# Norm gains folded into the rows of w_out, and the lower halves of w_out moved from GpSimd to VectorE

**Trace summary.** How to read it: one execution, slowest core, us unless ns; L and a number is a source line. 1 busy time by engine, 2 the same in 40 slices (tenths; PEclk the granted TensorE clock), 3 DMA queues, 4 the chain that set the end, 5 groups by cost and what they waited for, 6 DMA issues and landing times.

```text
span 1240.6 us, 15170 instructions
## 1 busy us (share of the span) xinstructions
PE 1095.8 (88%) x5344; PEld 898.1 (72%) x5345; DVE 830.5 (67%) x774; ACT 666.7 (54%) x803; POOL 381.6 (31%) x455
## 2 busy tenths in 40 slices
PE   5999999979988899930799999999999999999940
PEld 4888888847876678830588888888888888888830
DVE  5423146665775544357469889899888988998926
ACT  5222122133775433230467878787878787887720
POOL 4038049920375343063012222122212221223110
PEclk9999999986998999965799999999999999999975
DMA  7211110030010101150499999999999999999729
GB/s 282 79 52 44 50 51 1 4 133 18 17 35 18 35 18 63 58 220 3 160 349 376 371 391 400 378 408 385 399 403 381 387 394 370 371 367 383 287 85 398
DMA packets 66571, 267.37 MB, mean 216 GB/s; under 512 B 15072, under 2 KB 15712, under 8 KB 49632
## 3 DMA queue, kind: packets, MB, share of 16 engines
q1 hardware_dynamic: 55584, 245.82, 51.8%
q0 software_dynamic: 9792, 16.80, 3.6%
q10 hardware_dynamic: 1152, 4.19, 0.8%
HBM read 259.96 MB, written 25.69 MB: 230 GB/s over the span
## 4 chain that ended last, share of the span: by engine, by line
PE 81%; DVE 8%; POOL 4%; ACT 2%; DMA 2%; issue 2%; POOLq 0%; SPq 0%; ACTq 0%; DVEq 0%
PE ps L1532 12%; PE ps L1534 12%; PE ps L1533 12%; PE ps L1684 10%; PE ps L1406 7%; PE ps L1689 5%; PE ps L1416 5%; PE ps L1418 5%; PE ps L1417 5%; PE ps L1497 4%; PE ps L1527 2%; POOL rp L575 1%; POOL inv L537 1%; PE ps L1621 1%; DVE h L1397 1%
## 5 line engine op out<-in xcount | busy, mean ns | idle before, releaser
L722 ACT ACTIVATE ew_hi<-ew_raw 128x2048 fp32r<-128x2048 f32 x198 | 374.2, 1914 | 74.2 <-DMA ew_raw<-in_expert_w_up 49.3
L1327 DVE TENSOR_TENSOR ew_lo<-ew_raw,ew_hi 128x2048 fp32r<-128x2048 f32 x128 | 287.6, 2288 | 33.8 <-ACT ew_hi L722 33.1
L1532 PE MATMUL ps<-ew_hi,xT_hi 128*128 128x512 f32 x528 | 210.7, 399 | 7.2 <-DVE ew_lo L1327 4.8
L1534 PE MATMUL ps<-ew_hi,xT_lo 128*128 128x512 f32 x528 | 207.3, 393 | 0.0
L1533 PE MATMUL ps<-ew_lo,xT_hi 128*128 128x512 f32 x528 | 207.2, 392 | 0.0
L1334 DVE TENSOR_TENSOR ew_lo<-ew_raw,ew_hi 128x2048 fp32r<-128x2048 f32 x65 | 147.8, 2290 | 19.8 <-ACT ew_hi L722 19.3
L661 POOL COPY idx<-slots 128x1 int32 (+1 forms) x33 | 38.3, 1161 | 295.0 <-ACT y L722 295.0
L1416 PE MATMUL ps<-w_hi,hn_lo 128*128 128x512 f32 x320 | 125.6, 393 | 0.8 <-DVE w_lo L1023 0.8
L1417 PE MATMUL ps<-w_lo,hn_hi 128*128 128x512 f32 x320 | 125.0, 391 | 0.0
L1418 PE MATMUL ps<-w_hi,hn_hi 128*128 128x512 f32 x320 | 124.8, 390 | 0.0
L1532 PEld LDWEIGHTS ps<-ew_hi,xT_hi 128*128 128x128 f32 x528 | 100.2, 190 | 27.8 <-issue 5.0
(11 more groups left out here) (255 smaller groups left out, 1906.7 us busy)
## 6 DMA issues: line engine op xcount, KB each, us to landing
ew_raw<-in_expert_w_gate SPq DMA_DIRECT2D x66, 1024.0 KB, 7.8
ew_raw<-in_expert_w_up SPq DMA_DIRECT2D x66, 1024.0 KB, 8.9
ew_raw<-in_expert_w_down SPq DMA_DIRECT2D x66, 1024.0 KB, 7.2
w_raw<-in_w_in SPq DMA_DIRECT2D x40, 256.0 KB, 2.7
yin<-expert_rows SPq DMA_DIRECT2D x8, 1024.0 KB, 12.2
xin<-in_x SPq DMA_DIRECT2D x8, 512.0 KB, 8.2
wo_raw<-in_w_out SPq DMA_DIRECT2D x1, 4096.0 KB, 12.9
h<-in_x SPq DMA_DIRECT2D x8, 512.0 KB, 3.4
```

The costliest lines, as they stand in the source:

```text
L722: return nc.scalar.activation(dst, src, ACT.Copy)
L1327: dve.tensor_tensor(ew_lo[:, c, :], ew_raw[:, c, :], ew_hi[:, c, :].bitcast(F32), ALU.subtract)\
L1532: pe.matmul(dst, hi, w_hi, start=first, stop=False)
L1534: return pe.matmul(dst, lo, w_hi, start=False, stop=last)
```

**Starting point.**

- time, median of 3: 1246.05 us (1242.09 to 1246.37)
- the profiled execution: 1242.34 us, span 1240.6 us
- TensorE busy: 1095.8 us (88%), mean granted clock 0.939
- VectorE, ScalarE, GpSimd busy: 830.5, 666.7, 381.6 us
- 310 to 370 us: TensorE busy: 58.1 of 60 us, clock 1.00
- 370 to 390 us: TensorE busy: 13.8 of 20 us, clock 0.85
- 390 to 450 us: TensorE busy: 53.5 of 60 us, clock 0.98 to 1.00

**Task.**

```python
att = diff_attention(q, k, v, lam)
att = rms_norm(att, diff_out_norm_g[l]) * (1.0 - lambda_init)      # gain vector of 128, the same for 4 heads
...
sg = spatial_gating(su, sv, sgu_ln_g[l], sgu_ln_b[l], sgu_w[l], sgu_b[l])
sg = rms_norm(sg.reshape(B, S, SGU_GROUPS, SGU_GROUP_WIDTH), sgu_out_norm_g[l]).reshape(B, S, SGU_WIDTH)
mix = jnp.concatenate([att, sg], axis=-1)                          # 1024 columns
h = h + mix @ w_out[l]                                             # w_out 1024 x 1024, float32
```

**Patch.** The gain vectors are loaded as columns, one value a partition (five columns: one for the attention heads, four for the gating groups), since the columns of `mix` are the rows of `w_out`. ScalarE's copy that makes the upper half of a slice multiplies by this column. The lower half becomes raw * gain - upper, and is made by VectorE in its own loop over the units, behind `head_out(u - 2)`; GpSimd's function for it goes. GpSimd's norm of a block is one 128x512 multiplication instead of two.

```diff
--- before.py
+++ after.py
@@ -116,8 +116,7 @@
         at_ln = at_const[0]
         lng = const("lng", [P, WB], F32)
         lnb = const("lnb", [P, WB], F32)
-        gsgu = const("gsgu", [P, WB], F32)
-        gatt = const("gatt", [P, P], F32)
+        gmixed = const("gmixed", [P, 1 + G], F32)
         gq = const("gq", [P, DH], F32)
         gk = const("gk", [P, DH], F32)
         lam4 = const("lam4", [P, 4, DH], F32)
@@ -355,8 +354,8 @@
             return m.rearrange("p (k q) -> p q k", k=KD)
 
         SMALL = [(lng[:, :], sgu_ln_g.broadcast_to([P, WB])), (lnb[:, :], sgu_ln_b.broadcast_to([P, WB])),
-                 (gsgu[:, :], sgu_out_norm_g.rearrange("l g d -> l (g d)").broadcast_to([P, WB])),
-                 (gatt[:, :], diff_out_norm_g.broadcast_to([P, P])),
+                 (gmixed[:, 0:1], diff_out_norm_g.rearrange("l d -> d l")),
+                 (gmixed[:, 1:], sgu_out_norm_g[0].rearrange("g d -> d g")),
                  (gq[:, :], q_norm_g.broadcast_to([P, DH])), (gk[:, :], k_norm_g.broadcast_to([P, DH])),
                  (lam4[:, 0, :], lambda_q1.broadcast_to([P, DH])), (lam4[:, 1, :], lambda_q2.broadcast_to([P, DH])),
                  (lam4[:, 2, :], lambda_k1.broadcast_to([P, DH])), (lam4[:, 3, :], lambda_k2.broadcast_to([P, DH])),
@@ -398,6 +397,11 @@
         def one_bank(u):
 
             return UNITS[u][0] < 4
+
+        def gain_of(kk):
+
+            column = max(0, kk - H + 1)
+            return gmixed[:, column:column + 1]
 
         def score_slot(u, m):
 
@@ -545,7 +549,7 @@
                                pattern=[[0, G], [-1, P]], channel_multiplier=1).then_inc(ws_masked, 1)
 
             pool.tensor_scalar(gq[:, :], gq[:, :], DH ** -0.5, None, ALU.mult).then_inc(consts_done, 1)
-            pool.tensor_scalar(gatt[:, :], gatt[:, :], 1.0 - LAMBDA_INIT, None, ALU.mult).then_inc(consts_done, 1)
+            pool.tensor_scalar(gmixed[:, 0:1], gmixed[:, 0:1], 1.0 - LAMBDA_INIT, None, ALU.mult).then_inc(consts_done, 1)
             pool.wait_ge(consts_done, 2)
 
 
@@ -589,12 +593,6 @@
             rotate(2 * T - 1)
 
 
-            def lower_out_weights(kk):
-
-                pool.wait_ge(wo_hi_done, kk + 1)
-                pool.tensor_tensor(wo_lo[:, kk, :], wo_raw[:, kk, :], wo_hi[kk][:, :].bitcast(F32), ALU.subtract)\
-                    .then_inc(wo_lo_done, 1)
-
             def normalise(i):
 
                 m, t = normed[i]
@@ -603,16 +601,10 @@
                 pool.wait_ge(sums_done, 2 * T + H * (i + 1))
                 rstd(r, sums[:, i % 2, 0:H], P).then_inc(inv_done, 1)
                 pool.wait_ge(inv_done, 2 * T + i + 1)
-                link(pool.tensor_tensor(mt, mt, r.unsqueeze(2).broadcast_to([P, H, P]), ALU.mult))
-                if m is su:
-                    pool.tensor_tensor(su[:, t, :], su[:, t, :], gsgu[:, :], ALU.mult).then_inc(sg_done, 1)
-                else:
-                    pool.tensor_tensor(mt, mt, gatt[:, :].unsqueeze(1).broadcast_to([P, H, P]), ALU.mult)\
-                        .then_inc(att_done, 1)
+                pool.tensor_tensor(mt, mt, r.unsqueeze(2).broadcast_to([P, H, P]), ALU.mult)\
+                    .then_inc(sg_done if m is su else att_done, 1)
 
             for u in range(H * T + 1):
-                for kk in out_weights_at.get(u, ()):
-                    lower_out_weights(kk)
                 if u in norm_at:
                     normalise(list(norm_at).index(u))
 
@@ -827,7 +819,7 @@
                     act.wait_ge(a_turned, done_groups(BIG - 2 if kk == 4 else BIG - 1))
                 else:
                     act.wait_ge(o_ready, BIG)
-                copy(wo_hi[kk][:, :], wo_raw[:, kk, :]).then_inc(wo_hi_done, 1)
+                nc.scalar.activation(wo_hi[kk][:, :], wo_raw[:, kk, :], ACT.Copy, scale=gain_of(kk)).then_inc(wo_hi_done, 1)
 
             exponentials(0, 0)
             exponentials(0, 1)
@@ -1152,6 +1144,13 @@
                 dve.tensor_scalar(att[:, t, P * hd:P * hd + P], bank(7)[:, 0:P], linv[:, u, 0:1], None, ALU.mult)\
                     .then_inc(o_done, 1)
 
+            def lower_out_weights(kk):
+
+                dve.wait_ge(wo_hi_done, kk + 1)
+                dve.scalar_tensor_tensor(out=wo_lo[:, kk, :], in0=wo_raw[:, kk, :], scalar=gain_of(kk),
+                                         in1=wo_hi[kk][:, :].bitcast(F32), op0=ALU.mult, op1=ALU.subtract)\
+                    .then_inc(wo_lo_done, 1)
+
             def lower_part(t, part):
 
                 dve.wait_ge(half_hi_done, 2 * t + part + 1)
@@ -1177,6 +1176,8 @@
                     maximum(u + 2, 0)
                 if u >= 2:
                     head_out(u - 2)
+                for kk in out_weights_at.get(u, ()):
+                    lower_out_weights(kk)
                 if part_turned(u):
                     lower_part(*part_turned(u))
                 if u >= FIRST_OUT and out_step(u)[1] % 2:
```

**Forecast.** TensorE was taken to bound attention until about 365 us, then the hand-over between VectorE, ScalarE and TensorE. 6.9 + 2.3 + 2 - 4 made about +7 us, +8 with a lower clock: 1254 us, range 1246 to 1262.

**Outcome.** Run time went up by 1.5%.

The changed kernel took 1263.28 us (median of 4 runs, 1260.22 to 1264.11) against 1244.07 us for the kernel before: a ratio of 1.0146, 95% interval 1.0122 to 1.017. That is 19 us slower, where 8 us slower was forecast. The profiled execution took 1264.11 us with a span of 1262.3 us; granted clock 0.921 against 0.939.

A forecast was written before the change was run, and what follows sets the result against it.

The forecast's parts named there:

- VectorE would wait for ScalarE's upper half in units 4, 8 and 12: Attention units 4, 8 and 12: VectorE waits for ScalarE, leaving TensorE idle about 2.3 us each time, 6.9 us for three.
- a lower clock behind the new gaps: Behind TensorE's new gaps: a little for a lower clock, taking the sum from about +7 to +8 us.
- units 14 to 17 would about cancel out: Units 14 to 17: about 2.3 us and some 2 us added, against 4 us back with GpSimd quieter.
- new waits and work of 4.3 us: About 2.3 us more in unit 16, and some 2 us for lower halves in units 14, 15 and 17, less slack.
- 4 us of relief from GpSimd: VectorE's short operations, stretched while GpSimd worked: some 3 us come back, perhaps 1 us more in later units.
- The 2.3 us forecast for unit 16: Unit 16: two slices wait for ScalarE until 380.5 us, the combination ends near 383.3, about 2.3 us more.
- the factor in ScalarE's copy costs nothing: ScalarE's copy making the upper half of w_out: multiplying by the gain there should cost nothing.
- The other side: From 365 to 450 us: GpSimd's stretching costs more than seen and waits hide in slack, then 1239 us; faster 0.06.

**Why the prediction was right in its direction and wrong in its size.**

The main cause: the lower half of w_out stands in VectorE's ordered queue at a point where ScalarE's upper half is not ready. VectorE waits about 2.3 us (2.55, 2.30 and 2.16), holds back the combined weights of the next unit, and TensorE, which bounds units 4 to 14, stands idle three times for 2.1 us and runs at the half clock behind each gap. Letting VectorE make the same lower halves one unit later took the time from 1263.3 to 1239.2 us, with the same operations.

1. **That VectorE would wait for ScalarE's upper half in units 4, 8 and 12, and that TensorE would idle 2.3 us for each, 6.9 us in all: right, the exact sum in part by luck.** In the trace the gaps are 2.09, 2.11 and 2.03 us, 6.2 us together. With the gaps filled by other work for TensorE, so that only the lateness was left, units 4 to 14 took 55.25 us against 48.3 before: 6.9 us. Some 0.7 us of this is there without any wait, for with the lower halves one unit later the same units took 49.0 us.

2. **That a lower clock behind the new gaps would cost about 1 us: the step that failed.** It was called "a little". In the trace the granted clock of units 4 to 8, 8 to 12 and 12 to 14 is 0.87, 0.75 and 0.75 instead of 1.00; a score matmul of 0.50 us takes 0.79. Filling the gaps with 18 transposes of the identity each brought the clock back to 1.00 and shortened these units from 67.0 to 55.25 us, though VectorE's combined weights came as late as in the changed kernel. So the half clock cost 11.75 us there, 1.7 times what the lateness itself cost. The trace of the kernel before had shown the warning, and the prediction did not use it: after the gaps in the two rows below the granted clock fell to the half, from 373 to 377 and from 387 to 390 us, and that of 370 to 390 us is 0.85.

```profile
371.28 0.66 PE L1406 MATMUL ps<-ident,prob 128*128 128x128 f32 x4 [2.29 <-DVE prob L1145]
...
387.53 1.11 PE L1406 MATMUL ps<-ident,prob_small 128*128 128x128 f32 x4 [1.89 <-DVE prob_small L1145]
```

3. **That units 14 to 17 would about cancel out (new waits and work of 4.3 us against 4 us of relief from GpSimd): near in the net, by luck, as both parts were too small.** The stretch from unit 14 to the first matmul of the projection went from 25.67 to 27.58 us, 1.9 us more. With the lower halves one unit later, and so with the relief but without the waits for ScalarE, it took 20.51 us: relief, less the added work of VectorE, was 5.2 us there. The waits cost the other 7.1 us, of which TensorE's idle time makes 2.5 (7.2 instead of 4.7 us) and its slower matmuls at the half clock 4.6. So the clock was missing from this part of the sum too. What the changed kernel has here are two gaps of 1.86 and 2.17 us in which VectorE had waited for ScalarE; the kernel before had two of 2.29 and 1.89 us, behind a combination stretched to 2.94 us and a one-column operation stretched to 1.65 us beside GpSimd's lower halves. The 2.3 us forecast for unit 16 do not follow from the prediction's own times either: a combination that ends at 383.3 us, with transposes that ran from 380.59, makes 2.7. The gap there measured 2.17 us.

4. **That the factor in ScalarE's copy costs nothing: right for the time, not quite for the operation.** The copy takes 1.14 us instead of 1.05. Without gaps in units 4 to 14 it does not show: 1239.2 us with the gains folded in and 1239.1 us with the gains left as they were. With gaps, each gap is some 0.15 us longer by it and by VectorE's two-step operation (multiply and subtract). With only the lower halves moved, and no gains in them, the kernel took 1257.8 us; with these two forms of operation and factors of 1 it took 1262.1 us (1258.4 to 1265.1). This is the changed kernel's time within the scatter, so the runs show no part of the gains' values, of their loads or of GpSimd's saved work in the loss. What makes the 4.3 us between those two kernels is not shown.

5. **The other side**, a gain through less stretching by GpSimd, was named at 1239 us under the condition that the waits hide in slack. They did not hide. With the waits removed, the time is 1239.2 us.

The sum for units 4 to the projection, by these runs: 6.9 for the lateness, 11.75 for the clock behind it, 1.9 for the stretch from unit 14 on, together 20.6 of the 21.7 us between the two profiled spans. Outside it, 0.9 us are won behind the stage, and 2.1 us are lost before it, with a fall of the clock at 17 to 32 us of the changed kernel's profiled execution. That fall does not go with the change: the profile of the kernel with only the lower halves moved has it, with the old loads, and that of the kernel with factors of 1 has not.

What stays open is what sets the length of the stay at the half clock behind a gap. It was 14 us behind unit 9 in the profiled execution of the changed kernel and 4 us in that of the kernel with factors of 1, with a gap of 2.1 us in both. It makes some 5 us of difference between profiled executions; the four executions of the kernel with factors of 1 ran from 1258.4 us, at a mean granted clock of 0.928, to 1265.1 us, at 0.922.

**What to carry to other kernels.**

Before an operation moves to an engine that works in order, ask not only how long it takes there but whether its input is ready at that place: here 8 operations of 1.28 us left the kernel 4.6 us faster than before when they came one unit later, and the same operations cost 24 us more where most of them had to wait. A gap of 2 us on TensorE in a stage that it bounds is to be priced with the slower matmuls behind it, which here cost 11.75 us behind 6.9 us of lateness; the rows of the kernel before that stand behind its own gaps give a first price. Work that goes off GpSimd is worth more than its idle time suggests when VectorE reads two operands from SBUF (the on-chip memory that both engines use) beside it: here the stretch from unit 14 on became 5.2 us shorter, added work included.

**What the runs showed of the hardware.**

In the three profiled kernels with gaps of 1.9 to 2.1 us in otherwise busy TensorE work (units 5, 9 and 13), each gap was followed by a fall of the granted clock from 2.4 to 1.2 GHz. The Trainium skill, "TensorE: Matmul & The Clock Gate", Part 1, says that the clock follows how busy TensorE has been of late; by that rule, work put into the gaps should keep the clock up, and the runs agree (1.00 instead of 0.75 to 0.87, and 9.2 us of the whole time). A single long gap was not needed: with the lower halves one unit later the clock fell at about 385 us, behind several waits of which the longest was 1.2 us. How long the clock stays down differed from one profiled execution to the next.

VectorE's operations with two operands in SBUF waited out GpSimd's where GpSimd's had begun first. In the kernel before, a combination of 128x640 took 2.94 us while GpSimd made a lower half, and in the kernel with the lower halves on VectorE, one unit later, 0.89 us:

```profile
367.84 0.89 DVE L1137 SCALAR_TENSOR_TENSOR prob<-prob,mixc 128x640 f32<-128x640 f32 x1
```

Even an operation on one column took 1.65 us instead of 0.22. GpSimd's rows of the kernel before, and this operation's:

```profile
368.19 2.35 POOL L595 TENSOR_TENSOR wo_lo<-wo_raw,wo_hi 128x1024 fp32r<-128x1024 f32 x1
...
379.59 7.08 POOL L595 TENSOR_TENSOR wo_lo<-wo_raw,wo_hi 128x1024 fp32r<-128x1024 f32 x3 [2.80 <-ACT wo_hi L722]
...
385.04 1.65 DVE L1143 SCALAR_TENSOR_TENSOR mixc<-lsum,lam,linv 128x1 f32<-128x1 f32 x1
```

The combination began at 368.28 us, behind GpSimd's row, and ended at 371.22, 0.7 us after GpSimd's; the operation on one column ended at 386.69, and GpSimd's at 386.67. Where VectorE came first it was not stretched: the 128x896 combination of unit 4 began at 319.20 us, 0.4 us before GpSimd's lower half, and took its usual 1.15 us. The Trainium skill, "SBUF — State Buffer", section "SBUF: two separate sides", describes the port pair that the two engines share as "an exclusive lock, not a bandwidth split", held by whichever comes first for the whole instruction; the trace agrees, in these ends and in this order. GpSimd's second gain multiplication held VectorE up too: with the lower halves on VectorE one unit later and the gains left on GpSimd, the one-column operation of unit 14 took 1.28 us beside a 128x512 multiplication of 1.28 us, and 0.22 us with the gains folded in. In the whole time this does not show (1239.1 against 1239.2 us).
